# Stick-breaking value products with split values as the stationary side and two query tiles of split weights as the moving side

## What was changed

The front splits every tile of values into a high and a low part, side by side in 128 columns per head, and stores them in a new DRAM array; cached values are split in the front too. The unit now belongs to a pair of query tiles that share their key tiles. The transposed weights of both tiles are split into `wh` (copy by ScalarE) and `wl` (rest by VectorE), up to 256 columns per key tile. The products have the split values as fp32r stationary side and the split weights as moving side, so the result has 64 rows for the high and 64 for the low part of the values; ScalarE copies one half and VectorE adds the other. The result is already transposed, so the second transpose of the attention output on TensorE goes, and its split reads SBUF. Values are loaded by chunks of four key tiles, in one buffer, when the earlier products have freed them. In the slots, the products stand in the same slot as the transposes, in its third part. The cut diff:

```diff
...
-        by = {G_GATE: "D", SB_Q: "D", SB_K: "D"}
+        by = {G_GATE: "D", SB_Q: "D", SB_K: "D", SB_V: "D"}
...
+            def value_stores():
+                for t, (b, j) in enumerate(tiles):
+                    yield plan.end(b, SB_V, j) + 2900
+                    sp.wait_ge(s_pjd, plan.pj.freed(b, SB_V, j))
+                    row = NEW_KEY_COL if t == LAST else t * P
+                    sp.dma_start(vS[row:row + P, :], raw(vs[:]).rearrange("p h n -> p (h n)")).then_inc(s_vd, 16)
...
-                        act.activation(ng[:, q % 2], bank, ACT.Copy).then_inc(s_pja, 1)
+                        if g == SB_V:
+                            act.activation(ng[:, q % 2], bank, ACT.Copy).then_inc(s_vc, 1)
+                            n = plan.value(b, j)
+                            if n:
+                                act.wait_ge(s_vd, 16 * n)
+                            act.activation(vs_high, by_heads(bank), ACT.Copy).then_inc(s_vh, 1)
+                        else:
+                            act.activation(ng[:, q % 2], bank, ACT.Copy).then_inc(s_pja, 1)
...
+            def value_rests():
+                for b, j in tiles:
+                    s = b, SB_V, j
+                    yield plan.end(*s) + 1500
+                    dve.wait_ge(s_vh, plan.value(b, j) + 1)
+                    dve.tensor_tensor(vs_low, by_heads(pj[:, plan.pj.bank(*s)]), raw(vs_high), ALU.subtract).then_inc(s_pjd, 1)
...
-MG = 4
+MG = 3
...
-    jobs += [Job(MB - 1, (h, h + 1), PAST // P + 1, True) for h in range(0, SB_HEADS, 2)]
+    jobs += [Job(MB - 1, (h,), PAST // P + 1, True) for h in range(SB_HEADS)]
...
-            for i in range(1 if job.sample else PROMPT[job.block]):
-                n = job.keys if job.sample else FIRST[job.block] + i + 1
-                hi = n
+            for i in range(0, 1 if job.sample else PROMPT[job.block], 2):
+                pair = [(MTS[-1] - 1, job.keys)] if job.sample else [(i + d, FIRST[job.block] + i + d + 1) for d in range(2)]
+                hi = pair[-1][1]
                 while hi > 0:
                     lo = (hi - 1) // UT * UT
-                    units.append(Unit(k, e, h, MTS[-1] - 1 if job.sample else i, hi - lo, lo, hi == n, lo == 0))
+                    for d, (tile, n) in enumerate(pair):
+                        units.append(Unit(k, e, h, tile, min(hi, n) - lo, lo, min(hi, n) == n, lo == 0, d,
+                                          len(pair) if d == len(pair) - 1 else 0))
                     hi = lo
...
-        v = m.sb("v", [P, 2, NK, HD])
+        v = m.sb("v", [P, NK, 2 * HD], F32R)
...
-        ssum = m.sb("ssum", [P, 1])
-        wt = m.sb("wt", [P, 3, 512])
-        ms = m.sb("ms", [P, MT, 512])
+        ssum = m.sb("ssum", [P, 2])
+        wh = m.sb("wh", [P, UT, 2 * P], F32R)
+        wl = m.sb("wl", [P, UT, 2 * P], F32R)
...
+            def load_v(k, e, lo, hi, at):
+                job = jobs[k]
+                key0 = SEQ if job.sample else 0
+                slot = value_slot(jobs, k, e, lo)
+                cols = slice(job.heads[e] * 2 * HD, (job.heads[e] + 1) * 2 * HD)
+                sp.dma_start(raw(v[:, slot:slot + hi - lo]), vS[key0 + lo * P:key0 + hi * P, cols]
+                             .rearrange("(t p) c -> p t c", p=P)).then_inc(s_v[at], 16)
...
-                    pe.wait_ge(s_wt, u)
+                    pe.wait_ge(s_wl, u)
                 for c in range(units[u].n):
                     mm = pe.transpose(tp[:, c * P:(c + 1) * P], g[:, u % 2, c * P:(c + 1) * P], idt[:])
                 mm.then_inc(s_tr, 1)
 
             def values(u):
                 un = units[u]
-                p = un.job % 2
-                tt = tiles_done[u]
-                if u == job_first[un.job]:
-                    pe.wait_ge(s_v[p], v_need[un.job])
-                if un.first and tt >= 1:
-                    pe.wait_ge(s_of, tt)
-                pe.wait_ge(s_wt, u + 1)
-                for c in range(un.n):
-                    mm = pe.matmul(po[:, tt % 2 * HD:(tt % 2 + 1) * HD], wt[:, u % 3, c * P:(c + 1) * P],
-                                   v[:, p, un.e * jobs[un.job].keys + un.lo + c],
-                                   start=(un.first and c == 0), stop=(un.last and c == un.n - 1))
+                group = units[u - un.members + 1:u + 1]
+                for at, count in sorted({value_need[un.job, un.e, un.lo + c] for c in range(un.n)}):
+                    pe.wait_ge(s_v[at], count)
+                if un.first and outs[u]:
+                    pe.wait_ge(s_of, outs[u])
+                pe.wait_ge(s_wl, u + 1)
+                order = [(0, wh)] + [(c, half) for c in range(1, un.n) for half in (wh, wl)] + [(0, wl)]
+                for k, (c, half) in enumerate(order):
+                    cols = slice(sum(x.n <= c for x in group) * P, un.members * P)
+                    slot = value_slot(jobs, un.job, un.e, un.lo + c)
+                    mm = pe.matmul(po[:, cols], v[:, slot], half[:, c, cols], start=(un.first and k == 0),
+                                   stop=(un.last and k == len(order) - 1))
                 mm.then_inc(s_pv, 1)
 
...
-                for a2 in range(2):
-                    k = plan.use["mix", b, j, a2]
-                    yield plan.start[k]
-                    free(k)
-                    if a2 == 0:
-                        pe.wait_ge(s_mg[t % MG], 16 * (t // MG + 1))
-                    elif j == 0:
-                        pe.wait_ge(s_of, outs_done(b))
-                    src = mg[:, t % MG] if a2 == 0 else ms[:, j]
-                    for c in range(4):
-                        mm = pe.transpose(dp[:, k % BANKS, c * P:(c + 1) * P], src[:, c * P:(c + 1) * P], idt[:])
-                    mm.then_inc(s_full, 1)
+                k = plan.use["mix", b, j, 0]
+                yield plan.start[k]
+                free(k)
+                pe.wait_ge(s_mg[t % MG], 16 * (t // MG + 1))
+                for c in range(4):
+                    mm = pe.transpose(dp[:, k % BANKS, c * P:(c + 1) * P], mg[:, t % MG, c * P:(c + 1) * P], idt[:])
+                mm.then_inc(s_full, 1)
...
             def part1(u):
-                if u(3) is not None:
-                    values(u(3))
-
-            def part2(u):
                 if u(-1) is not None:
                     logits(u(-1))
+
+            def part2(u):
+                if u(2) is not None and units[u(2)].members:
+                    values(u(2))
...
+            def transposed(u):
+                un = units[u]
+                act.wait_ge(s_tr, u + 1)
+                if ended[u]:
+                    act.wait_ge(s_pv, ended[u])
+                act.activation(wh[:, 0:un.n, un.side * P:(un.side + 1) * P],
+                               tp[:, 0:un.n * P].rearrange("p (c k) -> p c k", k=P), ACT.Copy).then_inc(s_wh, 1)
+
             def output(u):
                 un = units[u]
-                if un.last:
-                    tt = tiles_done[u]
-                    b = jobs[un.job].block
-                    act.wait_ge(s_pv, u + 1)
-                    if b and tt == outs_done(b - 1):
-                        act.wait_ge(s_full, plan.full("mix", b - 1, MTS[b - 1] - 1, 1))
-                    act.activation(ms[:, un.tile, un.h * HD:(un.h + 1) * HD], po[:, tt % 2 * HD:(tt % 2 + 1) * HD], ACT.Copy).then_inc(s_of, 1)
+                b = jobs[un.job].block
+                act.wait_ge(s_pv, ended[u] + 1)
+                if b and outs[u] == outs_done(b - 1):
+                    act.wait_ge(s_ml, rows_before[b])
+                main, other = 64 * (un.h % 2), 64 * (1 - un.h % 2)
+                tile = un.tile - un.members + 1
+                act.activation(ms[main:main + HD, un.h // 2, tile * P:(un.tile + 1) * P], po[other:other + HD, 0:un.members * P],
+                               ACT.Copy).then_inc(s_oh, 1)
+
+            def mixed_high():
+                for b in range(MB):
+                    for j in range(MTS[b]):
+                        k = plan.use["mix", b, j, 0]
+                        yield plan.end[k] + 1
+                        act.wait_ge(s_full, k + 1)
+                        if j == 0:
+                            act.wait_ge(s_of, outs_done(b))
+                        act.activation(xh[:, KC // 2:KC, j * P:(j + 1) * P], ms[:, :, j * P:(j + 1) * P], ACT.Copy).then_inc(s_mh, 1)
...
             def part1(u):
+                if u(2) is not None:
+                    transposed(u(2))
                 if u(1) is not None:
                     weights(u(1))
 
             def part2(u):
-                if u(3) is not None:
+                if u(3) is not None and units[u(3)].last and units[u(3)].members:
                     output(u(3))
                 if u(-1) is not None:
                     absolute(u(-1))
...
             def transposed(u):
-                n = units[u].n * P
-                dve.wait_ge(s_tr, u + 1)
-                if u >= 3:
-                    dve.wait_ge(s_pv, u - 2)
```

(77 more changed lines are left out.)

107 lines of the change are left out of this document (74 added, 33 removed).

## What the kernel has to compute

```python
def sb_block(q, q_pos, k, v, k_pos):
    z = jnp.einsum('bqhd,bkhd->bhqk', q, k) * SB_HD ** -0.5
    mask = (k_pos[None, :] < q_pos[:, None])[None, None]
    log_beta = jax.nn.log_sigmoid(z)
    l = jnp.where(mask, jax.nn.log_sigmoid(-z), 0.0)
    c = lax.cumsum(l, axis=3, reverse=True) - l
    w = jnp.where(mask, jnp.exp(log_beta + c), 0.0)
    return jnp.einsum('bhqk,bkhd->bqhd', w, v)
...
def finish(x, o_gla, gate, o_sb, gla_norm_g, w_out, norm2_g, w_up, w_down):
...
    mix = jnp.concatenate([og, o_sb.reshape(B, T, SB_WIDTH)], axis=-1).astype(x.dtype)
    h = x + mix @ w_out
    u = rmsnorm(h, norm2_g).astype(x.dtype) @ w_up
    return h + jnp.square(jax.nn.relu(u)) @ w_down
```

## Baseline

| what | value |
|---|---|
| time, median of 3 (lowest to highest) | 3158.73 us (3157.32 to 3159.23) |
| span of the profiled execution | 3157.6 us |
| TensorE products busy | 3075.0 us, 97% |
| TensorE weight loads busy | 2641.9 us, 84% |
| VectorE busy | 1891.9 us, 60% |
| ScalarE busy | 1696.4 us, 54% |
| GpSimd busy | 1101.8 us, 35% |
| value products, busy of 2256 matmul records | 293.8 us |

### One profiled run, no edit

How to read it: one execution, slowest core, us unless ns; L and a number is a source line. 1 busy time by engine, 2 the same in 40 slices (tenths; PEclk the granted TensorE clock), 3 DMA queues, 4 the chain that set the end, 5 groups by cost and what they waited for, 6 DMA issues and landing times. The chain is left out here.

```text
span 3157.6 us, 48786 instructions
## 1 busy us (share of the span) xinstructions
PE 3075.0 (97%) x18258; PEld 2641.9 (84%) x18258; DVE 1891.9 (60%) x3388; ACT 1696.4 (54%) x3148; POOL 1101.8 (35%) x642
## 2 busy tenths in 40 slices
PE   8999999999689999999999999999999999999999
PEld 6887888877589999888888988888898888889998
DVE  3655746456346666666565777767667667653333
ACT  4444443343457766555654766666656565543443
POOL 0321414115236653333333323322333333334665
PEclk9999999999779999999999999999999999999999
DMA  5663736434536553332233333232233333333443
GB/s 191 183 180 117 214 119 188 131 124 127 174 105 203 174 184 104 113 112 88 91 105 105 105 118 92 79 109 90 74 117 124 127 97 102 98 99 121 134 146 111
DMA packets 310747, 400.66 MB, mean 127 GB/s; under 512 B 70433, under 2 KB 225074, under 8 KB 309490
## 3 DMA queue, kind: packets, MB, share of 16 engines
q1 hardware_dynamic: 310514, 397.55, 40.6%
HBM read 339.95 MB, written 57.54 MB: 126 GB/s over the span
## 5 line engine op out<-in xcount | busy, mean ns | idle before, releaser
L1865 POOL TENSOR_TENSOR st_ul<-st_ur,st_uh 128x1024 fp32r<-128x1024 f32 x180 | 428.6, 2403 | 804.6 <-ACT st_uh L1673 804.6
L1872 POOL TENSOR_TENSOR st_dl<-st_dr,st_dh 128x1024 fp32r<-128x1024 f32 x180 | 430.6, 2413 | 613.5 <-ACT st_dh L1683 613.5
L1839 DVE TENSOR_TENSOR st_ya<-st_ya,st_dp 128x512 f32<-128x512 f32 x544 | 368.9, 681 | 97.2 <-PE st_dp L1593 96.0
L1640 ACT ACTIVATE st_a<-st_z 128x512 f32<-128x512 f32 (+3 forms) x336 | 177.0, 527 | 381.2 <-PE st_z L1452 252.7
L1765 DVE TENSOR_TENSOR_SCAN st_g<-st_z,st_g,st_a 128x511 f32<-128x511 f32 (+3 forms) x336 | 371.1, 1104 | 15.6 <-DVE st_g L1758 0.5
L1826 DVE TENSOR_TENSOR st_tl<-st_dp,st_th 128x512 fp32r<-128x512 f32 (+2 forms) x168 | 96.8, 576 | 437.4 <-ACT st_dp L1721 437.3
L1593 PE MATMUL st_dp<-st_dh,st_th 128*128 128x512 f32 x1020 | 337.1, 403 | 0.7 <-DVE st_ya L1839 0.6
L1593 PE MATMUL st_dp<-st_dh,st_tl 128*128 128x512 f32 x1020 | 337.2, 401 | 0.0
L1475 PEld LDWEIGHTS st_po<-st_v,st_wt 128*128 128x128 f32 x2256 | 303.5, 194 | 39.9 <-DMA st_v<-out_new_v 10.5
L1593 PE MATMUL st_dp<-st_dl,st_th 128*128 128x512 f32 x1020 | 334.6, 400 | 0.0
L499 PE MATMUL fr_pj<-fr_wl,fr_xh 128*128 128x512 f32 x816 | 330.7, 405 | 0.0
(11 more groups left out here) (165 smaller groups left out, 5733.5 us busy)
## 6 DMA issues: line engine op xcount, KB each, us to landing
st_ur<-in_w_up SPq DMA_DIRECT2D x75, 1024.0 KB, 5.4
st_dr<-in_w_down SPq DMA_DIRECT2D x75, 1024.0 KB, 4.9
fr_wr<-in_w_in SPq DMA_DIRECT2D x96, 512.0 KB, 4.4
st_ur<-in_w_out SPq DMA_DIRECT2D x10, 1024.0 KB, 5.0
st_dr<-in_w_out SPq DMA_DIRECT2D x10, 1024.0 KB, 5.4
fr_xb<-in_x SPq DMA_DIRECT2D x17, 512.0 KB, 4.6
st_ya<-in_x SPq DMA_DIRECT2D x17, 512.0 KB, 7.5
out_y<-st_ya SPq DMA_DIRECT2D x16, 512.0 KB, 3.9
```

Of the source, the lines that this page charges most:

```text
L1839: dve.tensor_tensor(part, part, dp[:, k % BANKS], ALU.add).then_inc(s_fd, 1)
L1865: pool.tensor_tensor(ul[:, c], ur[:, c], raw(uh[:, c]), ALU.subtract).then_inc(s_ul, 1)
L1872: pool.tensor_tensor(dl[:, k], dr[:, k], raw(dh[:, k]), ALU.subtract).then_inc(s_dl, 1)
```

## A guess before measuring

TensorE was taken to bound the kernel from about 1200 to 2800 us: 3158.7 - 102 (work removed) + 20 (stalls) + 5 (front) = 3082 us, predicted as 3080 us, range 3045 to 3122 us.

## Timing with the edit

The edit cost 5.7% of the run time.

The changed kernel takes 3337.6 us (median, 3334.42 to 3340.73), against 3158.08 us for the kernel before, measured with it: 1.057 times, 95% interval 1.0557 to 1.0583, so 180 us slower. The profiled execution has a span of 3338.9 us against 3157.6.

The account below looks back on a forecast made before the run.

Parts of the forecast that it names:

- TensorE sets the time in the woven stretch, and what it saves there shortens the end as long as hand-overs stay hidden.: From about 1200 to 2800 us TensorE, busy 400.00 of 400.00 us in 2400 to 2800, sets the time; savings shorten the end.
- The change of products saves 95 us, the dropped transposes 7.: On TensorE, 2256 value-matmul records (228 us) become 1232 (121 and 12 us); 68 mixed-tile transposes go; together 102 us.
- 0.12 us of stall for each of 168 value groups, 20 us.: Transpose, copy, rest and product now share one slot; TensorE's guessed stall per value group adds 20 us.
- busy shares of near 75% for ScalarE and VectorE: Where the change acts, with ScalarE's 336 added copies and VectorE's copy made a subtraction, both engines stand near 75%.
- The front costs 5 us, since weights are loaded ahead.: The front's extra copies, rests and stores, one buffer deep, add 5 us.
- Block 0's attention is unchanged.: Block 0's attention, which waits on its chain, was counted as unchanged.
- The worst case that the prediction named, 3191 us: Each of 168 value groups stalls TensorE for VectorE's whole 0.68 us rest, 114 us not 20; the front costs 20.

## Review

### Why the prediction was wrong

The prediction was 3080 us, faster by about 79; the measured time is 3337.6 us, slower by 180.

The main cause: the value products were put in the slot of their own transposes, behind ScalarE's copy and VectorE's rest, and TensorE, which had no slack there, stood still until the rest was done (the copy is the high part of the transposed weights, the rest what is left after it). In the woven stretch of attention and dense work TensorE idles 209.6 us, against 17.4 before; 128.3 us of it lie before value products that wait for the rest, 34.2 us before the next transposes, which wait for it too. With nothing changed but the place of the products in TensorE's order, a third of a slot later, the kernel took 3196.65 us; with nothing changed but the copies, earlier in their slots, 3187.44 us; with both, 3139.1 us, 198.5 us less with all the work still there. And the old kernel, with no product or copy added or dropped, took 3540.74 us in place of 3154 when it was only put into the new order, its logits with it.

The steps one by one:

- *TensorE sets the time in the woven stretch, and what it saves there shortens the end as long as hand-overs stay hidden.* Right, with its condition, and the condition failed.
- *The change of products saves 95 us, the dropped transposes 7.* Right in size, the products somewhat under. Issued twice, the old products cost 242.06 us more and the new ones 129.02 us, a saving of 113 us; the transposes were not priced by a run. With the waits mended (the kernel of 3077.75 us below), TensorE's busy time in the woven stretch is 1824.0 us against 1928.6, 104.6 us less.
- *0.12 us of stall for each of 168 value groups, 20 us.* This is the step that failed. TensorE waited 128.3 us for the rest before value products, 0.76 us for each of the 168 groups, and 34.2 us before the next transposes, a wait that the prediction did not have at all. With the smaller waits its idle time grew by 192.2 us (209.6 - 17.4), nearly ten times the 20 us. The guess stood beside busy shares of near 75% for ScalarE and VectorE; in the longer stretch after the change they were 64% and 63%, and TensorE waited all the same. A copy waits for its turn, not for a free engine: in one slot of the changed kernel the transposes ended at 2201.53 us and ScalarE's copy began at 2203.43, because three steps of the MLP stood ahead of it in ScalarE's order, the first of them waiting for TensorE until 2201.81. VectorE's rest, behind a step of the MLP and the softplus step, began at 2205.07. From transposes to products 4.4 us went by, of which the copy and the rest are 1.27.
- *Left out: the clock.* TensorE's mean granted clock in the woven stretch was 1.00 before and 0.96 after. For the same instructions (10349 and 10355 recorded) it was busy 1903.9 us in the changed kernel and 1824.0 us with the waits mended, 79.9 us more. Taken in steps of 2 us and weighted by TensorE's busy time, the lower clock cost 71 us in the one and 13 us in the other, so it explains some 58 of these; the rest was not taken apart.
- *The front costs 5 us, since weights are loaded ahead.* Too small: the changed front with the old second phase took 19 us more than the kernel before. Making the split from the copy in SBUF, in a stream of its own, took 17.6 us off again.
- *Block 0's attention is unchanged.* Nearly: it took 43.2 us in place of 48.3 (853.5 to 896.7 against 836.8 to 885.1).
- *Not counted: the gated tile's fourth buffer.* Its loss made TensorE wait 19.5 us; moving that tile's transposes behind one output tile took 10.5 us off.
- *Not counted: the earlier place of the logits, in the second part of the slot.* Behind the larger waits it cost little (5.7 us of waits before logits in the changed kernel); with the products later and the copies earlier, 30.3 us of waits stood there. The logits back in the third part, together with the fourth gated tile one output tile later, took 33.2 us off.

The woven stretch can be told in these terms: 1946.0 - 104.6 (work) + 192.2 (idle) + 79.9 (the same instructions taking longer) = 2113.5 us. They are differences of the same few measured times, so that they add up proves nothing; that the idle time is the cause is shown by the runs in which only the place of the products or of the copies moved. The worst case that the prediction named, 3191 us, had the value groups' stall at 114 us, not far from the 128.3 measured. It was still 147 us short, since it had no wait before the transposes, none for the gated tile, and no clock.

The idea of the change was sound, as runs showed that were made after the result. With the copies earlier, the products later, the logits back in the third part, the fourth gated tile behind the second output tile and the front's split taken from SBUF, all products and splits being those of the change, the kernel took 3077.75 us, 0.9758 times the kernel before (0.974 to 0.9775). That this lies so near the predicted 3080 us does not bear the prediction out: it priced another order.

### What to carry to other kernels

Where each engine runs a fixed order, price a new hand-over by what stands ahead of it in the orders of the engines in between, and count how many parts of a slot lie between producer and consumer; the busy shares of those engines say little. When a change puts one more engine between two steps of a full engine, move the later step back and the added steps forward (here 141 and 150 us, 198.5 us together), and look for the second step that waits for the same reader, here the transposes into the one PSUM tile. If a change that removes work makes a kernel slower, compare idle time and granted clock of the full engine before doubting the work it saved.

### What the runs showed of the hardware that was not expected

One record of an f32 product of 64 columns, with f32 weights, holds TensorE as long as a whole fp32r product of mostly 256 columns. Each old value product issued twice added 242.06 us over 2256 records, 0.107 us each; each new one issued twice added 129.02 us over 1232 products (104 key tiles of the 616 with 128 columns), 0.105 us each. An f32 product leaves two records, so it takes 0.215 us, twice the new one's time for a quarter of its columns. The gain came from 1232 records in place of 2256 at the same time each; the products themselves are not fewer (1128 before).

A wait can cost more than its length. In the kernel after, TensorE stood still for 4.08 us before a value group, and then ran at the lower of its two levels, 1.2 GHz (columns: stretch, us, PE busy, clock, DMA share, GB/s):

```profile
2202.00:2204.00 2.00, 2.00 (x12) 1.00 0.89 367
...
2400.00:2402.00 2.00, 0.00 (x0) 1.00 0.01 4
2402.00:2404.00 2.00, 0.17 (x1) 0.64 0.00 0
2404.00:2406.00 2.00, 2.00 (x9) 0.50 0.89 267
2406.00:2408.00 2.00, 2.00 (x6) 0.50 1.08 364
2408.00:2410.00 2.00, 2.00 (x10) 0.65 0.08 24
2410.00:2412.00 2.00, 2.00 (x10) 1.00 0.00 0
```

The products of that group then began 0.21 to 0.22 us apart (from the timeline):

```profile
2403.83 0.77 PE L1584 MATMUL st_po<-st_wh,st_v 128*128 128x256 f32 x2 [4.08 <-DVE st_wl L1902]
2404.39 0.41 PE L1584 MATMUL st_po<-st_wl,st_v 128*128 128x256 f32 x1
2404.61 0.41 PE L1584 MATMUL st_po<-st_wh,st_v 128*128 128x256 f32 x1
2404.82 0.41 PE L1584 MATMUL st_po<-st_wl,st_v 128*128 128x256 f32 x1
```

At full clock 256 columns begin 0.118 us apart (278 in 32.74 us). In the same kernel the wait of 1.71 us at 2204 us was followed by a clock of 1.00. The transfers from 2404 to 2408 us are not what lowered it: from 2402 to 2404 us it was down to 0.64 at a DMA share of 0.00, and from 2202 to 2204 us, with TensorE busy, it was 1.00 at a share of 0.89. Over whole woven stretches the mean clock falls as TensorE's idle time grows: 1.00 with 17.4 us idle (before), 0.99 with 43.6 (the mended kernel of 3077.75 us), 0.98 with 122.9 (the products alone a third of a slot later), 0.96 with 209.6 (the changed kernel), 0.94 with 255.2 (the old kernel in the new order). The Trainium skill, "TensorE: Matmul & The Clock Gate", section "What's actually happening", says that the array's clock is throttled by default and that activity releases it; the trace agrees, 0.50 from 2404 to 2408 us after the gap and 1.00 from 2410 us on.

Where the clock differs, busy time is no measure of work saved: the changed kernel's TensorE was busy 3056.3 us and the mended one's 2971.7 us with 17166 recorded instructions each. The Trainium skill, "Perfetto Trace Analysis", section "Identifying the Most-Contended Engine", warns that the busy share of matmuls is not a good measure of how near TensorE is to its limit. The page's reason is that pipelined instructions look smaller in the trace; these two numbers bear the warning out for another reason, which is in the larger part the clock.
